# A mixer's output product in three float32r passes by token part, and the weights' low parts made on another engine

## The chip, the core and the metric

The kernel runs on one core of one Trainium2 chip. The time is that of the whole launch on the device, in microseconds (us). TensorE (PE) multiplies, VectorE (DVE), ScalarE (ACT) and GpSimd (POOL) work element by element, and SyncE (SP) issues most transfers.

## The reference, cut to what matters

Two layers' worth of mixing on 1024 prompt tokens and 8 sample tokens (1032 together), all in float32. The part that the change touches:

```python
proj = u @ w_in                                        # 56 tiles of 128 columns are made in the scan's turns
...
y, h_new = _ssd(xh, dt, A, Bm, Cm, h0)                 # scan over 8 chunks of 128 tokens, 8 groups of heads
...
yg = yg * lax.rsqrt(jnp.mean(jnp.square(yg), -1, keepdims=True) + RMS_EPS)
y_b = (yg.reshape(b, L, D_INNER) * ssm_norm_g).astype(x.dtype) @ w_ssm_out     # 2048 -> 1024
merged = jax.nn.sigmoid(gate_a) * y_a + jax.nn.sigmoid(gate_b) * y_b
```

A short convolution branch, the output projection and a mixture of experts follow.

## The kernel before

Everything is kept with features on the 128 partitions and tokens along the free dimension; 1032 tokens are three parts of 344 (`SUB`). A product can be made in two ways. Plain float32: one `matmul` call, which the profile shows as two records. Split: each operand is divided into a high part (a copy in the type float32r) and a low part (the rest), and three float32r matmuls are summed: high x high, high x low, low x high. In `projection` the weights' high part is made by ScalarE (`high`, L961) and the low part by GpSimd (`low`, L801), for 128 x 1024 weights at a time, in three rotating buffers (`pair_hi`, `pair_lo`) from six load slots (`wslot`).

**The turns.** Turn g makes six tiles of the input projection for group g (18 subturns `sub(s)`, each 24 matmuls) while the scan of group g - 1 runs between them: after subturn 0 `tails`, after every odd subturn up to 15 chunk c = s // 2: `outputs(c)` (L2061 to L2067), `scores(c + 1)`, and `rms(c - 1)` (L2075), the mean of squares over the group's features. The eight sample tokens are the ninth chunk; their mean is `rms(8)` after subturn 17. For each chunk VectorE takes up the state (`carry`, L1495 to L1501), gates (`gate`, L1517 and L1520), makes the next chunk's operands (`operands`, L1467 to L1488, the last of which releases `outputs`), and applies the norm (`apply`, L1528). Between chunks it does half convolutions (`conv`, L1447 to L1455) and the samples' states (L1540 to L1568). ScalarE copies subturns out of PSUM (L1045) and makes the exponentials (L1005, L1009) and the norm's root (`rms_side`, a Ln at L1021 and an Exp at L1023, each with a table load). GpSimd makes the low parts, two `diag_turn` products a turn (L810), and stores the normed rows to `yb_dram` once `normed` has counted the group's nine chunks.

Each engine runs its own list in program order; waits are on semaphores. `unit_high` counts high parts, `unit_split` low parts, `proj_done` and `raw_ready` subturns made and copied, `yb_done` finished output tiles.

**The output product.** After the last group, SP reads yb back from `yb_dram` into two areas and loads the weights in 512 KB halves. `out_tile(h)` makes output tile h for all three token parts at once, in plain float32 (L2158), from the loaded weights and rows. ScalarE has put the gate through a sigmoid (L1114) and VectorE multiplies it in (L1617). Then the short convolution's products start; GpSimd alone makes both parts of their weights (`split`, L830 and L832).

Of the kernel before, what the change touches and what calls it, by code (L numbers as in the profile page):

```python
# [99 lines left out]
def build(nc, t, o):  # L100
# [3 lines left out]
    with ctx:  # L104
# [20 lines left out]
        with ExitStack() as moe:  # L125
            x_parts = moe.enter_context(nc.sbuf_tensor("x_parts", [P, 6 * D], F32R))
            moe.enter_context(nc.sbuf_tensor("below_we_parts", [P, S0 - 6 * D], F32))
            we_parts = moe.enter_context(nc.sbuf_tensor("we_parts", [P, V2 - S0 + 4 * D], F32R))
        u_hi_f = ctx.enter_context(nc.sbuf_tensor("u_hi", [P, PR0], F32R))
# [31 lines left out]
        yb = [arena[:, x:x + KD * TOK].rearrange("p (k t) -> p k t", k=KD) for x in (PR0, V2)]  # L161
# [100 lines left out]
        w_hi, w_lo = zip(*[tile_parts(f) for f in (w_even, w_odd)])  # L262
# [206 lines left out]
        def _(sp):  # L469
# [75 lines left out]
            def turn(g, ssd, units=range(6)):  # L545
# [8 lines left out]
                for u in units:  # L554
                    if (g, u) != (GROUPS, 3):
                        sp.wait_ge(unit_split, g * 6 + (u + 1))
                    if g < GROUPS - 1:
                        load_unit(u, group_cols(g + 1)[u])
                    elif g == GROUPS - 1 or u < 2:
                        load_unit(u, COL_GB + (6 * (g - GROUPS + 1) + u) * P)  # L560
                    elif u != 3:
                        load_out((u - 2) // 2, (0, 1, 1, 0)[u - 2])
# [47 lines left out]
            sp.wait_ge(unit_split, 56)  # L610
            load_out(0, 1)
# [164 lines left out]
        def _(pool):  # L776
# [1168 lines left out]
        def _(pe):  # L1945
# [78 lines left out]
            def turn(g, steps=range(18)):  # L2024
# [62 lines left out]
                for s in steps:  # L2087
# [24 lines left out]
                    if s == 17:  # L2112
                        rms(8)
# [298 lines left out]
```

## Time and profile before

| what | value |
|---|---|
| median of 3 runs | 2590.13 us (2589.63 to 2591.99) |
| the profiled execution's own time | 2590.1 us |
| its span (first to last instruction) | 2588.3 us |
| mean granted TensorE clock | 0.968 of full speed |
| TensorE busy | 2411.2 us, 93% |
| VectorE, ScalarE, GpSimd busy | 1621.9, 1154.2, 488.5 us |

The span is what the trace covers; 1.8 us lie around it. A busy share is an average over stages, so a stage has to be read by itself. Matmul records overlap: a record's own duration is longer than the distance to the next, and the time of many is the stage's length over their count.

### The profile page before, as it was taken

The page shows a single profiled execution, that of the slowest core. Times are in us where ns is not written, and L with a number is a line of the kernel's source. Part 1 is how long each engine was busy: PE and PEld are TensorE (multiplying, and loading weights), DVE is VectorE, ACT ScalarE, POOL GpSimd, SP SyncE. Part 2 cuts the span into 40 slices and gives each one's busy share as a digit, 9 for nine tenths or more (in the row PEclk, how much of TensorE's full clock was granted, in tenths as well). Part 3 has the DMA queues.
Part 4 walks back from the last instruction along what each step waited for, and adds up shares of the span by engine and source line. Part 5 has one row for each costly group of instructions (what it writes and reads, how often), then busy time and mean ns, then how long its engine had stood idle before and what let it go on. Part 6 is the DMA issues. An engine that isn't in the chain of part 4 may idle for free.

```text
span 2588.3 us, 32569 instructions
## 1 busy us (share of the span) xinstructions
PE 2411.2 (93%) x13088; PEld 1995.2 (77%) x13088; DVE 1621.9 (63%) x2534; ACT 1154.2 (45%) x1445; POOL 488.5 (19%) x309
## 2 busy tenths in 40 slices
PE   5999999999998999999999999999759999999975
PEld 3978888888888888666999988755348888888851
DVE  5369889898898881000223321147758988889869
ACT  2336776766767764000000000000128787878850
POOL 1112212212122120000434421100002222222210
PEclk8999999999999999999999999999869999999988
DMA  9372233223322414111111131131239999999963
GB/s 335 117 249 66 76 103 83 77 68 106 89 66 81 119 52 166 49 33 49 41 49 49 41 115 41 33 94 65 114 128 368 375 381 382 385 381 374 375 227 148
DMA packets 247321, 398.14 MB, mean 154 GB/s; under 512 B 18013, under 2 KB 168293, under 8 KB 244061
## 3 DMA queue, kind: packets, MB, share of 16 engines
q1 hardware_dynamic: 224194, 345.42, 39.2%
q0 software_dynamic: 14048, 34.39, 3.4%
q10 hardware_dynamic: 8928, 16.26, 2.0%
q8 instruction: 103, 1.69, 0.3%
q14 instruction: 48, 0.39, 0.0%
HBM read 365.30 MB, written 48.14 MB: 160 GB/s over the span
## 4 chain that ended last, share of the span: by engine, by line
PE 73%; DVE 16%; ACT 6%; issue 3%; DMA 2%; SPq 0%; ACTq 0%; POOLq 0%; DVEq 0%; POOL 0%
PE bank L2019 9%; PE bank L2158 9%; PE bank L2021 9%; PE bank L2020 8%; PE bank L2252 5%; PE bank L2298 5%; PE bank L2300 4%; PE bank L2299 4%; PE bank L2184 4%; DVE arena L1455 3%; PE bank L2316 2%; PE bank L2319 2%; PE bank L2320 2%; DVE arena L1543 1%; DVE arena L1520 1%
## 5 line engine op out<-in xcount | busy, mean ns | idle before, releaser
L2019 PE MATMUL bank<-u_hi,w_pairs 128*128 128x344 f32 x1344 | 447.4, 333 | 1.4 <-DVE u_lo L1357 1.4
L2021 PE MATMUL bank<-u_hi,w_pairs 128*128 128x344 f32 x1344 | 431.0, 321 | 0.0
L2020 PE MATMUL bank<-u_lo,w_pairs 128*128 128x344 f32 x1344 | 430.9, 321 | 0.0
L1745 DVE TENSOR_TENSOR we_parts<-u_whole,we_parts 128x2048 fp32r<-128x2048 f32 x129 | 295.8, 2293 | 62.6 <-ACT we_parts L1187 60.8
L2019 PEld LDWEIGHTS bank<-u_hi,w_pairs 128*128 128x128 f32 x1344 | 255.2, 190 | 12.2 <-issue 10.5
L1187 ACT ACTIVATE we_parts<-u_whole 128x2048 fp32r<-128x2048 f32 x129 | 247.7, 1920 | 37.9 <-PE bank L2316 24.6
L801 POOL TENSOR_TENSOR w_pairs<-arena,w_pairs 128x1024 fp32r<-128x1024 f32 x56 | 151.7, 2708 | 561.3 <-ACT w_pairs L961 561.1
L2020 PEld LDWEIGHTS bank<-u_lo,w_pairs 128*128 128x128 f32 x1344 | 254.6, 189 | 3.8 <-issue 3.8
L2021 PEld LDWEIGHTS bank<-u_hi,w_pairs 128*128 128x128 f32 x1344 | 254.2, 189 | 0.0
L2158 PE MATMUL bank<-arena 128*128 128x344 f32 x768 | 222.2, 452 | 0.0
L2298 PE MATMUL bank<-we_parts,x_parts 128*128 128x512 f32 x512 | 213.4, 417 | 3.7 <-DVE we_parts L1745 1.9
L2158 PEld LDWEIGHTS bank<-arena 128*128 128x128 f32 x768 | 145.9, 190 | 76.0
L2300 PE MATMUL bank<-we_parts,x_parts 128*128 128x512 f32 x512 | 201.8, 394 | 0.0
L2299 PE MATMUL bank<-we_parts,x_parts 128*128 128x512 f32 x512 | 200.9, 392 | 0.0
L888 POOL TENSOR_TENSOR arena<-arena 128x1 f32<-128x1 f32 x65 | 73.3, 1127 | 484.8 <-issue 435.8
L1455 DVE SCALAR_TENSOR_TENSOR arena<-arena 128x512 f32<-128x512 f32 (+3 forms) x192 | 158.9, 828 | 3.4
L2019 PE MATMUL bank<-u_hi,w_even 128*128 128x344 f32 x480 | 155.8, 325 | 2.3 <-DVE arena L1644 1.7
L1617 DVE TENSOR_TENSOR arena<-arena,bank 128x344 f32<-128x344 f32 x24 | 12.3, 513 | 229.6 <-PE bank L2158 229.6
L2020 PE MATMUL bank<-u_lo,w_even 128*128 128x344 f32 x480 | 153.3, 319 | 0.0
L2021 PE MATMUL bank<-u_hi,w_even 128*128 128x344 f32 x480 | 153.3, 319 | 0.0
L1745 DVE TENSOR_TENSOR we_parts<-arena,we_parts 128x2048 fp32r<-128x2048 f32 x65 | 148.4, 2283 | 0.5 <-ACT we_parts L1187 0.4
L1045 ACT ACTIVATE arena<-bank 128x344 f32<-128x344 f32 x168 | 74.4, 448 | 154.9 <-PE bank L2021 151.8
(346 smaller groups left out, 4877.7 us busy)
## 6 DMA issues: line engine op xcount, KB each, us to landing
u_whole<-in_w_moe_dram SPq DMA_DIRECT2D x128, 1024.0 KB, 7.8
arena<-in_w_moe_dram SPq DMA_DIRECT2D x64, 1024.0 KB, 7.9
arena<-in_w_in_dram SPq DMA_DIRECT2D x88, 512.0 KB, 5.4
arena<-in_w_ada_dram SPq DMA_DIRECT2D x24, 1024.0 KB, 7.0
arena<-cum_dram ACTq DMA_DIRECT2D x62, 256.0 KB, 3.2
yb_dram<-arena POOLq DMA_DIRECT2D x8, 1032.0 KB, 5.0
arena<-in_state_ssm_dram SPq DMA_DIRECT2D x16, 512.0 KB, 5.3
out_dram<-arena SPq DMA_DIRECT2D x16, 512.0 KB, 5.1
```

The source lines that it names most:

```text
L801: pool.tensor_tensor(pair_lo[u % 3], wslot[u], pair_hi[u % 3].bitcast(F32), ALU.subtract).then_inc(unit_split, 1)
L1187: act.activation(w_his[parts_of(n, j)], wraw[slot], ACT.Copy).then_inc(whi_ready, 1)
L1455: last = dve.scalar_tensor_tensor(dst[:, start:hi], src[:, start - back:hi - back], w(3 - back), dst[:, start:hi], ALU.mult, ALU.add)
L1745: dve.tensor_tensor(w_los[v], wraw[slot], w_his[v].bitcast(F32), ALU.subtract).then_inc(wlo_ready, 1)
L2019: pe.matmul(out, hi[:, k, :], u_hi[:, k, at], start=(k == 0), stop=False)
L2020: pe.matmul(out, hi[:, k, :], u_lo[:, k, at], start=False, stop=False)
L2021: last = pe.matmul(out, lo[:, k, :], u_hi[:, k, at], start=False, stop=(k == KD - 1))
L2158: last = pe.matmul(banks[first + part][:, 0:SUB], wslot[slot][:, k, :], yb[1 - half][:, k, part * SUB:(part + 1) * SUB], start=(half == 0 ...
L2252: last = pe.matmul(banks[2 * (i % 2) + half][0:rows, :], merged[:, k, i * P:i * P + rows], w_o[:, k, 512 * half:512 * half + 512], start=( ...
L2298: pe.matmul(out, xt_hi[b][:, at], w_his[v][:, cols], start=(kk == 0), stop=False)
L2299: pe.matmul(out, xt_hi[b][:, at], w_los[v][:, cols], start=False, stop=False)
L2300: last = pe.matmul(out, xt_lo[b][:, at], w_his[v][:, cols], start=False, stop=(kk == KD - 1))
```

## The change

It has three parts.

- The output product is made split, in three passes by token part: 24 tiles `out_tile(i)`, part i // 8, output tile i % 8. Each tile takes two halves of weights, so the weights are loaded three times (48 loads of 512 KB into slots 0 and 5, `load_out(m)`), each divided by ScalarE (`out_high(m)`) and VectorE (`out_low(m)`) into three buffers. The yb rows are loaded by part and half (`load_yb`, six loads), divided in eight steps a part (`yb_high`, `yb_low`) before the part's first tile. `load_yb(2, x)` stands on SP's list before `load_out(18)` and waits for part 0's eight tiles.
- In the turns VectorE makes the weights' low parts (48 of the 56), at fixed places of its list: after chunks 0, 2, 3, 5, 6 and at the scan's end. GpSimd makes the first eight as before.
- The samples' mean (`rms(8)` on TensorE and `rms_side(8)` on ScalarE) moves from subturn 17 to behind subturn 0 of the next turn.

Buffer declarations and counts that only follow from this are left out of the diff:

```diff
...
-            def load_out(h, half):
-                sp.dma_start(wslot[(2, 1, 5, 4)[2 * (h % 2) + half]], w_ssm_v[:, KD * (1 - half):KD * (2 - half),
-                                                                         h * P:(h + 1) * P]).then_inc(
-                    w_landed[(2, 1, 5, 4)[2 * (h % 2) + half]], 16)
+            def load_out(m):
+                h, half = m // 2 % KD, m % 2
+                if m >= 2:
+                    sp.wait_ge(unit_split, 56 + m - 1)
+                load(5 * half, w_ssm_v[:, KD * half:KD * (half + 1), h * P:(h + 1) * P])
+            def load_yb(part, x):
+                sp.dma_start(yb_raw[part % 2][x], yb_v[:, KD * x:KD * (x + 1), part * SUB:(part + 1) * SUB]).then_inc(
+                    yb_landed[x], 16)
...
-            sp.wait_ge(unit_split, 56)
-            load_out(0, 1)
+            sp.wait_ge(unit_split, 55)
+            load_out(0)
             sp.wait_ge(normed, 72)
             sp.wait_ge(hs_stored, 256)
             sp.wait_ge(pstate_stored, 128)
             yb_v = yb_dram.rearrange("k p t -> p k t")
             sp.wait_ge(stage_stored, 7 * 16)
-            sp.dma_start(yb[1][:, 0:6, :], yb_v[:, KD:KD + 6, :]).then_inc(yb_landed[1], 16)
+            load_yb(0, 0)
             sp.wait_ge(stage_stored, 8 * 16)
-            sp.dma_start(yb[1][:, 6:KD, :], yb_v[:, KD + 6:2 * KD, :]).then_inc(yb_landed[1], 16)
+            load_yb(0, 1)
+            load_yb(1, 0)
             sp.wait_ge(proj_done, 168)
-            sp.dma_start(yb[0], yb_v[:, 0:KD, :]).then_inc(yb_landed[0], 16)
-            for h in range(2, KD):
-                sp.wait_ge(yb_done, 3 * h - 3)
-                for half in range(2):
-                    load_out(h, half)
+            load_yb(1, 1)
+            for m in range(2, 48):
+                if m == 18:
+                    sp.wait_ge(yb_done, 8)
+                    for x in range(2):
+                        load_yb(2, x)
+                load_out(m)
...
-            sp.wait_ge(unit_split, 55)
+            sp.wait_ge(unit_split, 103)
             load_short(0, 0, 0)
-            sp.wait_ge(yb_done, 21)
+            sp.wait_ge(yb_done, 24)
             load_short(0, 0, 1)
...
             for g in range(1, GROUPS + 1):
-                low(g, 2)
-                low(g, 3)
                 diag_turn(g - 1, 0)
-                low(g, 4)
                 diag_turn(g - 1, 1)
-                low(g, 5)
-                for u in range(2):
-                    low(g + 1, u)
                 pool.wait_ge(pstate_stored, g * 16)
...
+                    if s == 0 and g >= 2:
+                        rms_side(8, gp - 1)
...
-                        if ssd:
-                            rms_side(8)
...
+            def out_high(m):
+                slot = 5 * (m % 2)
+                act.wait_ge(w_landed[slot], (144 if slot else 160) + 16 * (m // 2 + 1))
+                if m == 0:
+                    act.wait_ge(normed, 72)
+                    act.wait_ge(tail_stored, 768)
+                elif m == 1:
+                    act.wait_ge(unit_split, 53)
+                elif m == 2:
+                    act.wait_ge(unit_split, 56)
+                elif m % 2:
+                    act.wait_ge(proj_done, 168 + m // 2)
+                else:
+                    act.wait_ge(yb_done, m // 2 - 1)
+                act.activation(w_hi[m % 3], wslot[slot], ACT.Copy).then_inc(unit_high, 1)
+            def yb_high(part, n):
+                x, k = n // 4, 2 * (n % 4)
+                act.wait_ge(yb_landed[x], 16 * part + 16)
+                act.wait_ge(proj_done, 168)
+                if part:
+                    act.wait_ge(yb_done, 8 * part)
+                act.activation(yb_hi[x][:, k:k + 2, :], yb_raw[part % 2][x][:, k:k + 2, :], ACT.Copy).then_inc(u_hi_ready, 1)
+            for m in range(3):
+                out_high(m)
+            for n in range(8):
+                yb_high(0, n)
+            gate_b(0)
+            for i in range(3 * KD):
+                out_high(2 * i + 3) if 2 * i + 3 < 48 else None
+                if i % KD == KD - 1 and i + 1 < 3 * KD:
+                    for n in range(8):
+                        yb_high(i // KD + 1, n)
+                        if n == 3:
+                            out_high(2 * i + 4)
+                elif 2 * i + 4 < 48:
+                    out_high(2 * i + 4)
+                if i + 1 < KD:
+                    gate_b(i + 1)
...
+            def low(g, u):
+                dve.wait_ge(unit_high, g * 6 + (u + 1))
+                if (g, u) == (1, 2):
+                    dve.wait_ge(unit_split, 8)
+                dve.tensor_tensor(pair_lo[u % 3], wslot[u], pair_hi[u % 3].bitcast(F32),
+                                  ALU.subtract).then_inc(unit_split, 1)
...
+                    if c in (0, 2, 3, 5):
+                        low(g + 1, (2, 0, 3, 4, 0, 5)[c])
+                    if c == 6:
+                        low(g + 2, 0)
...
+                low(g + 2, 1)
...
+            def out_low(m):
+                dve.wait_ge(unit_high, 57 + m)
+                if m == 0:
+                    dve.wait_ge(unit_split, 56)
+                dve.tensor_tensor(w_lo[m % 3], wslot[5 * (m % 2)], w_hi[m % 3].bitcast(F32),
+                                  ALU.subtract).then_inc(unit_split, 1)
+            def yb_low(part, n):
+                x, k = n // 4, 2 * (n % 4)
+                at = slice(k, k + 2)
+                dve.wait_ge(u_hi_ready, 9 + 8 * part + n + 1)
+                dve.tensor_tensor(yb_lo[part % 2][x][:, at, :], yb_raw[part % 2][x][:, at, :],
+                                  yb_hi[x][:, at, :].bitcast(F32), ALU.subtract).then_inc(u_lo_ready, 1)
+            def merge_b(i):
+                part, h = i // KD, i % KD
                 dve.wait_ge(gsig_ready, h + 1)
-                for part in range(3):
-                    dve.wait_ge(yb_done, 3 * h + part + 1)
-                    m = merged_f[:, h * TOK + part * SUB:h * TOK + (part + 1) * SUB]
-                    dve.tensor_tensor(m, m, banks[(0 if h % 2 else 3) + part][:, 0:SUB], ALU.mult).then_inc(merged_b, 1)
+                dve.wait_ge(yb_done, i + 1)
+                m = merged_f[:, h * TOK + part * SUB:h * TOK + (part + 1) * SUB]
+                dve.tensor_tensor(m, m, banks[(i + 3) % 6][:, 0:SUB], ALU.mult).then_inc(merged_b, 1)
+            for m in range(3):
+                out_low(m)
+            for n in range(8):
+                yb_low(0, n)
+            for i in range(3 * KD):
+                if 2 * i + 3 < 48:
+                    out_low(2 * i + 3)
+                if i % KD == KD - 1 and i + 1 < 3 * KD:
+                    for n in range(8):
+                        yb_low(i // KD + 1, n)
+                        if n == 3:
+                            out_low(2 * i + 4)
+                elif 2 * i + 4 < 48:
+                    out_low(2 * i + 4)
+                merge_b(i)
...
+                    if s == 0 and g >= 2:
+                        rms(8, gp - 1)
...
-                    if s == 17:
-                        rms(8)
...
+            def out_tile(i):
+                part, h = i // KD, i % KD
+                out = banks[(i + 3) % 6][:, 0:SUB]
+                if i == 3:
+                    pe.wait_ge(raw_ready, 168)
+                if i >= 6:
+                    pe.wait_ge(merged_b, i - 5)
+                for x in range(2):
+                    m = 2 * i + x
+                    pe.wait_ge(unit_split, 57 + m)
+                    hi, lo = w_hi[m % 3], w_lo[m % 3]
+                    for k in range(KD):
+                        if h == 0 and k % 2 == 0:
+                            pe.wait_ge(u_lo_ready, 9 + 8 * part + 4 * x + k // 2 + 1)
+                        y_hi, y_lo = yb_hi[x][:, k, :], yb_lo[part % 2][x][:, k, :]
+                        pe.matmul(out, hi[:, k, :], y_hi, start=(x == 0 and k == 0), stop=False)
+                        pe.matmul(out, hi[:, k, :], y_lo, start=False, stop=False)
+                        last = pe.matmul(out, lo[:, k, :], y_hi, start=False, stop=(x == 1 and k == KD - 1))
+                    last.then_inc(yb_done if x else proj_done, 1)
+            for i in range(3 * KD):
+                out_tile(i)
```

## Rows read from the trace of the kernel before

**Rows 1.** The page's first part, TensorE's line: busy us, share, instructions.

```profile
PE 2411.2 (93%) x13088; PEld 1995.2 (77%) x13088; DVE 1621.9 (63%) x2534; ACT 1154.2 (45%) x1445; POOL 488.5 (19%) x309
```

**Rows 2.** Stages: us; PE, PEld, DVE, ACT, POOL busy (count); clock, DMA share, GB/s.

```profile
402.60:505.20 102.60, 95.86 (x660) 88.51 (x659) 89.74 (x196) 72.02 (x104) 20.88 (x9) 0.98 0.30 84
...
1010.00:1232.00 222.00, 222.00 (x770) 145.81 (x768) 11.80 (x23) 9.48 (x10) 4.23 (x2) 1.00 0.19 57
...
1245.00:1500.00 255.00, 255.00 (x1624) 254.49 (x1624) 82.85 (x69) 20.73 (x51) 107.12 (x46) 1.00 0.17 46
```

**Rows 3.** TensorE's timeline: start, us, instruction [idle before, releaser].

```profile
680.92 0.61 PE L2075 MATMUL bank<-arena 128*128 128x8 f32 x4 [2.11 <-ACT arena L1030]
...
691.41 0.70 PE L2061 MATMUL bank<-arena 128*128 128x256 f32 x2 [1.30 <-DVE arena L1488]
...
712.63 0.70 PE L2061 MATMUL bank<-arena 128*128 128x256 f32 x2 [1.46 <-DVE arena L1488]
...
726.62 0.70 PE L2061 MATMUL bank<-arena 128*128 128x256 f32 x2 [1.81 <-DVE arena L1488]
```

**Rows 4.** GpSimd's timeline in the same turn.

```profile
699.54 2.39 POOL L801 TENSOR_TENSOR w_pairs<-arena,w_pairs 128x1024 fp32r<-128x1024 f32 x1 [4.17 <-ACT w_pairs L961]
```

**Rows 5.** VectorE's timeline in the same turn.

```profile
680.79 0.61 DVE L1528 SCALAR_TENSOR_TENSOR arena<-arena 128x128 f32<-128x128 f32 x2 [3.10 <-ACT arena L1023]
...
689.87 0.69 DVE L1484 TENSOR_TENSOR arena<-arena 128x512 f32<-128x512 f32 x1 [3.05 <-ACT arena L1005]
...
692.75 0.42 DVE L1495 COPY arena<-bank 128x256 f32<-128x256 f32 x1 [1.11 <-PE bank L2064]
...
693.72 1.94 DVE L1520 TENSOR_TENSOR arena<-arena 128x256 f32<-128x256 f32 x1
...
699.54 2.93 DVE L1455 SCALAR_TENSOR_TENSOR arena<-arena 128x512 f32<-128x512 f32 x1
...
702.66 0.74 DVE L1455 SCALAR_TENSOR_TENSOR arena<-arena 128x512 f32<-128x512 f32 x1
...
718.71 2.58 DVE L1499 TENSOR_TENSOR arena<-arena 128x256 f32<-128x256 f32 x1
...
742.35 0.42 DVE L1499 TENSOR_TENSOR arena<-arena 128x256 f32<-128x256 f32 x1
...
752.15 2.63 DVE L1499 TENSOR_TENSOR arena<-arena 128x256 f32<-128x256 f32 x1 [1.32 <-PE bank L2067]
```

**Rows 6.** By tile, w_pairs and u_lo: ns min/median/max, first and last start.

```profile
L961 ACT ACTIVATE w_pairs<-arena x56: 1040/1050/1065, 45.9 to 982.4; 128x1024 fp32r<-128x1024 f32 x56
...
L801 POOL TENSOR_TENSOR w_pairs<-arena,w_pairs x56: 2350/2396/4407, 48.7 to 983.5; 128x1024 fp32r<-128x1024 f32 x56
...
L1357 DVE TENSOR_TENSOR u_lo<-u_whole,u_hi x9: 224/1225/1227, 58.7 to 104.7; 128x1024 fp32r<-128x1024 f32 x8, 128x64 fp32r<-128x64 f32 x1
```

**Rows 7.** Loads: line L531 (512 KB each), then two yb loads with KB, us.

```profile
DMA to landing us min/median/max: 3.6/5.0/7.0
...
arena<-yb_dram SPq DMA_DIRECT2D x1, 4128.0 KB, 12.5
...
arena<-yb_dram SPq DMA_DIRECT2D x1, 1032.0 KB, 6.0
```

**Rows 8.** Stages around a restart of TensorE, columns as in rows 2.

```profile
1905.00:1910.00 5.00, 0.00 (x0) 0.00 (x0) 1.52 (x1) 0.00 (x0) 3.39 (x2) 0.50 0.49 143
...
1920.00:1925.00 5.00, 5.00 (x18) 3.98 (x18) 0.00 (x0) 0.00 (x0) 0.00 (x0) 0.78 0.08 32
```

**Rows 9.** ScalarE's timeline at the turn's end.

```profile
681.48 1.28 ACT L1021 ACT_TABLE_LOAD   x1 [0.28 <-DVE arena L1528]
...
684.58 1.28 ACT L987 ACT_TABLE_LOAD   x1
...
689.21 0.63 ACT L1005 ACTIVATE arena<-arena 128x512 f32<-128x512 f32 x1
...
690.32 0.46 ACT L1045 ACTIVATE arena<-bank 128x344 f32<-128x344 f32 x1
```

More of the change, by code:

```diff
@@ L128, in build @@
             we_parts = moe.enter_context(nc.sbuf_tensor("we_parts", [P, V2 - S0 + 4 * D], F32R))
+        YH = KD * SUB
+        with ExitStack() as out_b:
+            out_b.enter_context(nc.sbuf_tensor("below_yb_left", [P, PR0], F32))
+            yb_left = [out_b.enter_context(nc.sbuf_tensor(f"yb_left{x}", [P, YH], F32R)) for x in range(3)]
+            out_b.enter_context(nc.sbuf_tensor("below_w_third", [P, D], F32))
+            w_third = out_b.enter_context(nc.sbuf_tensor("w_third", [P, 2 * D], F32R))
+            out_b.enter_context(nc.sbuf_tensor("below_yb_right", [P, V2 - W0 - 3 * D], F32))
+            yb_right = [out_b.enter_context(nc.sbuf_tensor(f"yb_right{x}", [P, YH], F32R)) for x in range(3)]
         u_hi_f = ctx.enter_context(nc.sbuf_tensor("u_hi", [P, PR0], F32R))
@@ L160, in build, with by_k @@
         yst = arena[:, YST0:YST0 + 2 * TOK].rearrange("p (j t) -> p j t", j=2)
-        yb = [arena[:, x:x + KD * TOK].rearrange("p (k t) -> p k t", k=KD) for x in (PR0, V2)]
+        def by_k(f):
+            return f.rearrange("p (k t) -> p k t", k=KD)
+        yb_hi = [by_k(yb_left[x][:, :]) for x in range(2)]
+        yb_lo = [[by_k(yb_right[0][:, :]), by_k(yb_right[1][:, :])], [by_k(yb_right[2][:, :]), by_k(yb_left[2][:, :])]]
+        yb_raw = [[by_k(arena[:, x:x + YH]) for x in xs] for xs in ((V2, V2 + YH), (V2 + 2 * YH, PR0 + 2 * YH))]
         wslot = [arena[:, W0 + u * D:W0 + (u + 1) * D].rearrange("p (k c) -> p k c", k=KD) for u in range(6)]
@@ L261, in build @@
         pair_hi, pair_lo = zip(*[tile_parts(w_pairs[:, 2 * D * v:2 * D * v + 2 * D]) for v in range(3)])
-        w_hi, w_lo = zip(*[tile_parts(f) for f in (w_even, w_odd)])
+        w_hi, w_lo = zip(*[tile_parts(f) for f in (w_even, w_odd, w_third)])
         merged_f = arena[:, S0:V2]
@@ L560, in turn @@
                         load_unit(u, COL_GB + (6 * (g - GROUPS + 1) + u) * P)
[L561 to L562 removed]
+                    elif u == 5:
+                        load_out(1)
                     if ssd and u == 1:
@@ L842, in split_short @@
                 for v in range(6):
-                    pool.wait_ge(w_landed[v % 3], i * 32 + ((160, 224, 208)[v % 3] + 16 * (v // 3 + 1)))
+                    pool.wait_ge(w_landed[v % 3], i * 32 + ((544, 160, 144)[v % 3] + 16 * (v // 3 + 1)))
                     if first and v == 0:
-                        pool.wait_ge(normed, 72)
-                        pool.wait_ge(tail_stored, 768)
+                        pool.wait_ge(yb_done, 23)
                     elif first and v == 1:
@@ L1013, in e_side, with rms_side @@
                         act.dma_start(cumb[c % 2], chunk_sums(gp * 8 + (c + 2))).then_inc(cum_landed[c % 2], 16)
-                def rms_side(c):
+                def rms_side(c, gp=gp):
                     w = P if c < 8 else NS
@@ L1109, in _, with gate_b @@
             turn(GROUPS + 1, range(6))
-            for h in range(KD):
+            def out_high(m):
[20 more added lines that the diff above has]
+                act.activation(yb_hi[x][:, k:k + 2, :], yb_raw[part % 2][x][:, k:k + 2, :], ACT.Copy).then_inc(u_hi_ready, 1)
+            def gate_b(h):
                 act.wait_ge(raw_ready, max(162, 147 + 3 * h))
@@ L2069, in outputs, with rms @@
                     last.then_inc(y_ready, 1)
-                def rms(c):
+                def rms(c, gp=gp):
                     w = P if c < 8 else NS
@@ L2143, in _ @@
             turn(GROUPS + 1, range(6))
-            def out_tile(h):
-                first = 0 if h % 2 else 3
-                for half in range(2):
-                    pe.wait_ge(yb_landed[1 - half], 16 if half else 32)
-                    slot = (2, 1, 5, 4)[2 * (h % 2) + half]
-                    pe.wait_ge(w_landed[slot], (160 if slot == 1 else 144) + 16 * (h // 2 + 1))
-                    for part in range(3):
-                        if half == 0 and h == 1:
-                            pe.wait_ge(raw_ready, 168)
-                        if half == 0 and h > 1:
-                            pe.wait_ge(merged_b, 3 * (h - 2) + part + 1)
-                        for k in range(KD):
-                            last = pe.matmul(banks[first + part][:, 0:SUB], wslot[slot][:, k, :],
-                                             yb[1 - half][:, k, part * SUB:(part + 1) * SUB],
-                                             start=(half == 0 and k == 0), stop=(half == 1 and k == KD - 1))
-                        if half == 1:
-                            last.then_inc(yb_done, 1)
@@ L2164, in _ @@
-            for h in range(KD):
-                out_tile(h)
+            def out_tile(i):
[17 more added lines that the diff above has]
+                    last.then_inc(yb_done if x else proj_done, 1)
```

10 lines of the change are left out of this document (4 added, 6 removed).

## The prediction

> **What bounds the kernel now.** The page's engine row comes first: TensorE is busy for 93% of the span [rows 1], so time can only be won where it waits or where its work gets shorter. The table by stage shows both places [rows 2]. One turn of the scan stage lasts 102.6 us, and TensorE is busy for 95.86 of it: 6.74 us are waits. VectorE is busy for 89.74 us of the same turn, so it has little room. The output product fills 222.0 us at 100% TensorE: 768 records of plain float32, two for each of 384 products, 0.578 us a product. The stage after it runs three-pass products of the same size without a gap: 1624 matmuls in 255.0 us, 0.157 us each, 0.471 us for three.
>
> Next, TensorE's own timeline shows where its 6.74 us lie [rows 3]: 2.11 us before the samples' mean, `rms(8)`, then 1.30, 1.46 and 1.81 us before `outputs(0)`, `(2)` and `(3)`, each released by VectorE's L1488. So within a turn VectorE's chain sets the pace. The timelines of GpSimd and VectorE, laid side by side, show what makes that chain long [rows 4, 5]. Wherever GpSimd runs a `low` (L801), VectorE's next operation with two inputs from the arena lasts until GpSimd is done: L1455 2.93 us against 0.74, L1499 2.58 against 0.42, and L1520, of the same 128 x 256, 1.94. A turn has four such holds: 1.5, 2.2, 2.2 and, at 752.15, 2.2 us again: 8.1 us. The other two lows fall where VectorE waits or reads PSUM.
>
> **The product itself.** 384 x 3 = 1152 matmuls at 0.157 us are 180.9 us against 222.0 [rows 2]: **-41.1 us** if its operands arrive.
>
> **What feeds it.** The 16 loads of 512 KB become 48, each followed by a high part on ScalarE (1.05 us) and a low part on VectorE; the nearest row for that is u_lo's, 1.225 us for the same 1024 columns and type [rows 6]. Two slots alternate, so per tile of 7.54 us of matmuls one slot needs a load (median 5.0 us, shortest 3.6 [rows 7]), 1.05, 1.225 and some 0.2 of hand-over: 7.5 us at the median. That just holds, because three weight buffers lie between it and TensorE. ScalarE has two high parts and a sigmoid of 1032 columns a tile (some 3.2 us by the 1.05 row), VectorE two low parts and a multiply (some 3 us): both covered.
>
> *Start.* Today the product follows the projection at once. Afterwards ScalarE's list is: last copy (0.45), `out_high` 0, 1, 2, and only then the first `yb_high`. `out_high(2)` needs the second load of slot 0, and SP issues that after `out_low(0)`: 0.45 + 1.05 + 1.23 + 0.2 = 2.9 us after the projection's end. On SP's queue it stands behind the last yb load (1376 KB, issued at 0.1). The yb rows give a slope of (12.5 - 6.0) us / 3096 KB = 2.1 us per 1024 KB [rows 7]; Alone the load would land between 2.9 + 3.6 and 2.9 + 5.0; I put it at 7.0 us. Then 1.05, a `yb_high` of 688 columns (about 0.71 by the 1.05 row), `out_low(2)` and `yb_low` behind it (1.23 + 0.82, partly overlapped): matmuls begin 10.2 us late. Bounds: 5.7 (the load is there in time) to 13. **+10.2.**
>
> *Second token part.* `yb_high` waits for the whole first part, so tile 8 starts 0.05 + 0.71 + 0.82 = **1.6** us late. SP, at load 18, waits for the same moment and issues two yb loads (2752 KB) ahead of it. Off the same slope the pair lands after about 9.5 us, load 18 at 11. Behind `out_high(18)` on ScalarE wait `yb_high` 4 to 7, and behind `out_low(18)` on VectorE their low parts, which the second half of tile 8 needs: 11 + 1.05 + 1.23 + 0.8 = 14.1, where that half would start at 5.4: **+8.7** (bounds 0 and 10). *Third part:* no yb load is in the way; 1.6 + 0.6 = **+2.2**.
>
> *Clock.* After an idle stretch the granted clock shows 0.50, that is 1.2 GHz, and comes back within the first slices of steady matmuls (0.78 in the slice from 1920) [rows 8]. Two gaps of 9 to 10 us at some 4 us of half speed each: **+4** (bounds 0 and 8). The Trainium skill's "TensorE: Matmul & The Clock Gate", section "HAM oscillation — how this bites in real kernels", speaks against this change: waits for data between bursts of matmuls put the array back to half clock each time, and work without gaps is better. By that rule all four gaps would pay, +8 in place of +4. The trace agrees in kind, with 0.50 after idle stretches.
>
> *End.* The short convolution's second weight is loaded only after the product's last tile (before: three tiles ahead): load 5.0, then GpSimd's split of two operations, at most 2 x 2.4 us by L801; the first weight's three subs run 72 x 0.157 = 11.3 us. Covered by 1.5 us; without that cover what exceeds 11.3 would show. Stage sum: -41.1 + 10.2 + 1.6 + 8.7 + 2.2 + 4 = **-14.4 us**.
>
> **The turns.** I follow VectorE's chain through one turn, later (+) or earlier (-) than in the rows [rows 3, 5, 9]. Six lows of 1.23 us join it; the four holds leave it. The samples' mean leaves the turn's end: TensorE's 2.11 us wait goes, and ScalarE's `rms_side(8)` (681.21 to 684.58, 3.4 us with its two table loads) moves behind the next turn's first copy and high part. Let chunk 7 start 1.0 late (where the walk settles). `apply(7)`: +1.0. `low` of unit 1 stands before `operands(0)`: today that chain is ready at 689.87 - 3.05 = 686.8, so it is at 689.0; ScalarE's L1005, 3.4 earlier, no longer holds L1484 (it waited 3.05 at 689.87). So L1484 and `outputs(0)`: -0.9, and TensorE, free 2.11 sooner, waits 2.5 us there. Now `apply(8)` waits for the moved `rms_side(8)`: e_side, copy 0.44, high 1.05, 3.1 for the Ln and Exp: `carry(0)`, before at 692.75, comes at +1.7. Two holds go (-1.5, -2.2), one low comes: `carry(1)` and `outputs(2)` -0.8. The third hold goes: VectorE -3.0 at `outputs(3)`, so the 1.81 us wait goes and TensorE is at -2.6. Two lows: `carry(4)` -0.5. At `carry(5)` VectorE had waited 1.32 us for TensorE and then been held 2.2; both are gone, two lows come, and chunk 7 starts 1.0 late again against TensorE's -2.6. So **-2.6 us** a turn, eight turns **-21 us**. Bounds: +5.2, if the holds lay in slack (a rival, below), 0, if the lows cost what the holds give (7.35 against 8.1), and -6.7, all of TensorE's waits.
>
> GpSimd keeps `diag_turn` (L810), which goes on holding VectorE. SP's next loads wait for the lows as before, in the same sequence, and a slot's load has a whole turn. GpSimd's yb store waits for the samples' `normed`, which comes some 2 us later; it must have landed by `apply(0)`, two chunks on, some 17 us after `carry(0)`: covered.
>
> By the Trainium skill's "SBUF — State Buffer", section "Who interferes with whom", a VectorE instruction with two SBUF inputs and a GpSimd instruction that reads SBUF exclude each other for the whole of an instruction. If all six lows held VectorE so, removing them would give 6 x 2.4 - 7.35 = 7.0 us a turn. The trace shows four holds out of six, 8.1 us, so the sum goes by 8.1.
>
> **Sum.** -14.4 - 21 = -35.4 against the profiled execution's 2590.1 us (span 2588.3, 1.8 around it); the median, 2590.13, is the same. **2555 us.**
>
> **Rivals.** *Turns give nothing* (13%): ScalarE's longer way to `carry(0)` (+1.7) and the six lows eat up the holds. For it: 7.35 against 8.1; against it: the 2.11 us wait vanishes in any case. 2590 - 14 = 2576. *Loads arrive in time* (13%): slots and yb interleave on the queue, so neither 8.7 nor 4 nor part of the 10.2 is paid: 2555 - 17 = 2538. *Feed-bound product* (8%): with loads at 6.3 us in place of 4.9 the slot's loop is 8.8 us, 1.2 more than a tile, 24 times: 2585. *Slower than before* (6%): VectorE becomes the bound of the turns, because the holds lay in slack: then a turn gains 7.35 and loses only 2.11, +5.2, +42 in eight, 2618. It decides from +1.8 us a turn on; against it speaks that TensorE's waits in the rows end on L1488 right behind the holds. *Every low held VectorE* (5%): the turns fall to TensorE's own 95.86 us, -54: 2590 - 14 - 54 = 2522; that is what the SBUF rule, taken whole, would do.
>
> **How the numbers follow.** My forecast has 55%, with its own range 2545 to 2566. With the first two rivals 81%: the range is 2536 to 2577. A difference of 0.2% (5 us) is about what a measurement of this kernel can tell. Forecast, first two rivals and the last are faster, and half of the feed-bound case: 90%; 4% within; 6% slower.
>
> **What would show it.** Right: a turn of about 100 us, no long L1499, L1520 or L1455 except beside L810, a 2 to 3 us wait before `outputs(0)` and none before `outputs(3)`; product stage of some 207 us with gaps of about 10 us at its start and 8 to 9 us inside tile 8. Wrong: a wait for `out_low` in every tile, a turn above 102.6 us, or no gap in tile 8.

## The result, and the profile after

The changed kernel takes 2560.39 us (median of four, 2560.16 to 2563.51) against 2590.14 (2589.63 to 2591.99): a ratio of 0.9887, 95% interval 0.9873 to 0.9901, some 30 us less. The forecast was 2555. The profiled execution is the slowest of the four, 2563.51 us, span 2561.8, so the profiled pair differs by 26.6 us, the medians by 29.8. In the page's first part TensorE is busy 37 us less than in [rows 1] with 384 records more:

```profile
PE 2373.9 (93%) x13472; PEld 2032.9 (79%) x13472; DVE 1693.4 (66%) x2654; ACT 1219.7 (48%) x1517; POOL 357.9 (14%) x261
```

The same stages as in [rows 2], one turn and the product, columns as there:

```profile
604.98:704.86 99.88, 94.53 (x660) 87.08 (x660) 88.96 (x203) 71.85 (x105) 4.55 (x4) 1.00 0.31 87
1005.47:1206.00 200.53, 187.62 (x1152) 186.57 (x1152) 82.78 (x91) 70.60 (x75) 4.28 (x2) 0.95 0.45 133
```

To compare kernels I cut the span at three points: the start of the first turn's state decay on VectorE (L1543 before, L1599 after), the end of the projection's last matmul, and the first matmul of the short convolution. Before, they lie at 203.51, 1010.25 and 1232.93, after at 204.78, 992.25 and 1206.67. The turns fell from 806.7 to 787.5 us (-19.3), the product with what leads up to it from 222.7 to 214.4 (-8.3); ahead of the first point 1.3 was lost, and behind the last nothing changed (1355.4 and 1355.1).

**In the turns.** TensorE's timeline over one period of 99.88 us, the waits that it names, to be held against [rows 3]:

```profile
615.34 0.70 PE L2163 MATMUL bank<-arena 128*128 128x256 f32 x2 [0.33 <-DVE arena L1544]
638.48 0.70 PE L2163 MATMUL bank<-arena 128*128 128x256 f32 x2 [0.74 <-DVE arena L1544]
665.82 0.71 PE L2177 MATMUL bank<-arena 128*128 128x128 f32 x4 [0.76 <-ACT arena L1043]
681.48 0.70 PE L2163 MATMUL bank<-arena 128*128 128x256 f32 x2 [2.06 <-DVE arena L1544]
...
702.70 0.70 PE L2163 MATMUL bank<-arena 128*128 128x256 f32 x2 [1.47 <-DVE arena L1544]
```

`outputs(0)` (681.48) now waits 2.06 us and `outputs(3)` (615.34) 0.33. `outputs(2)` waits 1.47 (702.70), as much as before, in this turn and two others; in the four turns in which the granted clock falls behind `outputs(0)` it doesn't wait (last section). VectorE's timeline shows why, against [rows 5]: the low part (L1631) costs 1.22 us, the state's multiply behind it (L1555, before L1499 with up to 2.63) takes its 0.42, and at the turn's end (here one turn earlier) two operations wait for ScalarE's root (the Exp at L1036), `apply(7)` for 3.10 and `apply(8)` for 3.69 us. One hold stands out, of an operation that [rows 5] doesn't have: four `tensor_scalar` in 2.16 us (they take 0.87 elsewhere), beside GpSimd's L830.

```profile
572.98 0.61 DVE L1584 SCALAR_TENSOR_TENSOR arena<-arena 128x128 f32<-128x128 f32 x2 [3.10 <-ACT arena L1036]
...
585.23 0.36 DVE L1584 SCALAR_TENSOR_TENSOR arena<-arena 128x8 f32<-128x8 f32 x2 [3.69 <-ACT arena L1036]
...
611.72 2.16 DVE L1533 TENSOR_SCALAR arena<-arena 128x128 f32<-128x128 f32 x4
...
620.64 1.22 DVE L1631 TENSOR_TENSOR w_pairs<-arena,w_pairs 128x1024 fp32r<-128x1024 f32 x1
621.78 0.42 DVE L1555 TENSOR_TENSOR arena<-arena 128x256 f32<-128x256 f32 x1
```

```profile
611.31 1.90 POOL L830 TENSOR_TENSOR arena<-arena 128x1024 f32<-128x1024 f32 x1 [4.49 <-PE bank L2183]
```

**At the product's start.** The timeline of all engines: GpSimd's last yb store (L840), SP's loads (L550 yb, L540 weights), ScalarE's third high part, TensorE's first matmul.

```profile
976.93 0.37 SPq L550 DMA_DIRECT2D arena<-yb_dram  x1
...
977.82 0.76 POOL L840 DMA_DIRECT2D yb_dram<-arena  x1 [65.00 <-DVE arena L1584]
...
986.53 0.99 SPq L550 DMA_DIRECT2D arena<-yb_dram  x2
...
992.28 0.36 SPq L550 DMA_DIRECT2D arena<-yb_dram  x1
...
994.97 0.37 SPq L540 DMA_DIRECT2D arena<-in_w_ssm_out_dram  x1
...
1002.22 1.06 ACT L1139 ACTIVATE w_third<-arena 128x1024 fp32r<-128x1024 f32 x1 [7.59 <-DMA arena<-in_w_ssm_out_dram]
1003.18 5.43 ACT L1148 ACTIVATE yb_left<-arena 128x688 fp32r<-128x688 f32 x8
...
1005.47 0.62 PE L2263 MATMUL bank<-yb_left,w_even 128*128 128x344 f32 x1 [13.22 <-DVE yb_right L1694]
```

Read it backwards. TensorE starts 13.22 us late on the first yb low part; that followed ScalarE's high parts (1003.18); these stood on ScalarE's list behind `out_high(2)`, which sat 7.59 us until load 2 had landed. SP had issued that load at 994.97, and 7.2 us passed, because yb loads of 1376 KB were in the queue ahead of it: of the three issued from 986.53 on the first had landed (992.83), the others landed only at 996.60 and 1000.39. And SP issued those only when the last yb store had landed, 8.7 us after 977.82.

**Inside tile 8 and at the third part**, the same view:

```profile
1067.42 0.99 SPq L550 DMA_DIRECT2D arena<-yb_dram  x2
...
1069.34 0.39 PE L2263 MATMUL bank<-yb_left,w_odd 128*128 128x344 f32 x1 [1.95 <-DVE yb_right L1694]
...
1080.65 1.06 ACT L1139 ACTIVATE w_even<-arena 128x1024 fp32r<-128x1024 f32 x1 [10.37 <-DMA arena<-in_w_ssm_out_dram]
...
1083.90 0.62 PE L2263 MATMUL bank<-yb_left,w_third 128*128 128x344 f32 x1 [9.00 <-DVE yb_left L1694]
...
1144.04 0.39 PE L2263 MATMUL bank<-yb_left,w_third 128*128 128x344 f32 x1 [1.95 <-DVE yb_right L1694]
```

Behind each of the four gaps the granted clock falls. The windows that begin with the first matmul after each gap, columns as in [rows 2]; the clock is the third figure from the end, to be held against [rows 8]:

```profile
1005.47:1013.00 7.53, 7.53 (x38) 7.53 (x39) 6.16 (x8) 6.56 (x8) 0.00 (x0) 0.78 0.24 72
1069.34:1076.00 6.66, 5.56 (x24) 5.27 (x24) 2.21 (x3) 0.95 (x2) 0.00 (x0) 0.74 1.05 379
1083.90:1091.00 7.10, 7.10 (x35) 7.10 (x36) 4.12 (x6) 2.49 (x3) 0.00 (x0) 0.76 0.51 148
1144.04:1151.00 6.96, 6.96 (x34) 6.96 (x35) 6.96 (x10) 5.63 (x8) 0.00 (x0) 0.75 0.27 79
```

The loads, from the page's DMA part, against [rows 7] (KB each, median us from issue to landing), and the low part by its line, against [rows 6]:

```profile
arena<-in_w_ssm_out_dram SPq DMA_DIRECT2D x48, 512.0 KB, 3.9
...
arena<-yb_dram SPq DMA_DIRECT2D x6, 1376.0 KB, 8.6
```

```profile
L1631 DVE TENSOR_TENSOR w_pairs<-arena,w_pairs x48: 1216/1221/1222, 196.3 to 970.3; 128x1024 fp32r<-128x1024 f32 x48
```

### The profile page after: what moved, and what is told of

It reads as the page before. It is cut to its first block, busy times and chain, and to the rows that moved or that the text cites. A ratio compares the mean times of both kernels' runs of the same rounds, so it can differ in the third digit from the quotient of the medians.

```text
span 2561.8 us, 33615 instructions
## 1 busy us (share of the span) xinstructions
PE 2373.9 (93%) x13472; PEld 2032.9 (79%) x13472; DVE 1693.4 (66%) x2654; ACT 1219.7 (48%) x1517; POOL 357.9 (14%) x261
## 4 chain that ended last, share of the span: by engine, by line
PE 61%; DVE 28%; ACT 5%; issue 3%; DMA 2%; SPq 0%; ACTq 0%; POOLq 0%; POOL 0%; DVEq 0%
PE bank L2121 6%; PE bank L2123 6%; PE bank L2122 6%; PE bank L2356 5%; PE bank L2402 5%; PE bank L2404 4%; PE bank L2403 4%; PE bank L2288 4%; DVE arena L1511 4%; PE bank L2263 2%; PE bank L2264 2%; PE bank L2265 2%; DVE arena L1533 2%; PE bank L2420 2%; PE bank L2423 2%
## 5 line engine op out<-in xcount | busy, mean ns | idle before, releaser
L2121 PEld LDWEIGHTS bank<-u_hi,w_pairs 128*128 128x128 f32 x1344 | 256.2, 191 | 12.2 <-issue 10.5
L1511 DVE SCALAR_TENSOR_TENSOR arena<-arena 128x512 f32<-128x512 f32 (+3 forms) x192 | 143.6, 748 | 3.4
L2356 PE MATMUL bank<-arena 128*128 128x512 f32 (+1 forms) x288 | 125.0, 593 | 1.2 <-DVE arena L1761 1.2
L1243 ACT ACTIVATE we_parts<-arena 128x2048 fp32r<-128x2048 f32 x65 | 124.2, 1910 | 0.0
L2402 PEld LDWEIGHTS bank<-we_parts,x_parts 128*128 128x128 f32 x512 | 96.8, 189 | 33.6 <-DVE x_parts L1957 13.3
```

Of the source, the lines that this page charges most:

```text
L1243: act.activation(w_his[parts_of(n, j)], wraw[slot], ACT.Copy).then_inc(whi_ready, 1)
L1511: last = dve.scalar_tensor_tensor(dst[:, start:hi], src[:, start - back:hi - back], w(3 - back), dst[:, start:hi], ALU.mult, ALU.add)
L2121: pe.matmul(out, hi[:, k, :], u_hi[:, k, at], start=(k == 0), stop=False)
L2356: last = pe.matmul(banks[2 * (i % 2) + half][0:rows, :], merged[:, k, i * P:i * P + rows], w_o[:, k, 512 * half:512 * half + 512], start=( ...
L2402: pe.matmul(out, xt_hi[b][:, at], w_his[v][:, cols], start=(kk == 0), stop=False)
```

## The experiments

All start from the changed kernel. "Turns" and "product" are the two stretches between the three points, from one profiled execution each; the ratio is to runs of the kernel before on the same chip. On the three chips of these runs the kernel before took 2589.4 (first four below the changed kernel), 2591.4 (next four) and 2590.5 us (best, best2), so medians of different chips compare to 1 or 2 us.

| run | median, us | ratio, 95% interval | turns | product |
|---|---|---|---|---|
| changed kernel | 2560.4 | 0.9887 (0.9873 to 0.9901) | 787.5 | 214.4 |
| product_only | 2578.7 | 0.9953 (0.9937 to 0.9970) | 806.6 | 212.5 |
| lows_only | 2562.6 | 0.9895 (0.9878 to 0.9911) | 789.3 | 212.6 |
| mean_only | 2579.3 | 0.9959 (0.9945 to 0.9973) | 805.5 | 214.8 |
| late_yb2 | 2549.4 | 0.9845 (0.9829 to 0.9862) | 787.1 | 203.5 |
| yb1_behind | 2555.6 | 0.9866 (0.9849 to 0.9882) | 787.1 | 211.0 |
| yb_first | 2551.1 | 0.9851 (0.9834 to 0.9867) | 787.1 | 206.5 |
| last_mean | 2559.9 (one run) | none | 787.8 | 213.7 |
| apply7_later | 2551.5 | 0.9852 (0.9835 to 0.9868) | 778.0 | 214.1 |
| best | 2531.4 | 0.9773 (0.9760 to 0.9787) | 777.9 | 194.8 |
| best2 | 2531.7 | 0.9772 (0.9758 to 0.9785) | 778.7 | 194.6 |

The product's column doesn't show one gap alone. In mean_only, yb1_behind, yb_first and last_mean the second gap of tile 8 is 10.5 to 10.6 us in place of 9.0, and the clock costs 1.1 to 2.0 us less (see the part on the clock below).

### The turns taken apart: product_only, lows_only, mean_only

Two edits, each undone by itself (lows_only, mean_only) and both together (product_only).

```diff
 # low parts back on GpSimd, off VectorE's list: mean_only, product_only
...
                 diag_turn(g - 1, 0)
+                low(g, 4)
                 diag_turn(g - 1, 1)
+                low(g, 5)
...
 # samples' mean back at the turn's end: lows_only, product_only (ScalarE's rms_side(8) in the same way)
-                    if s == 0 and g >= 2:
-                        rms(8, gp - 1)
...
+                    if s == 17:
+                        rms(8)
```

> The changed kernel with its turns put back: GpSimd makes the weights' low parts and the samples' mean stands at the turn's end, as before; only the output product differs from the kernel before. Theory (the turns gave 2.67 us each, and the two halves of the change don't touch one another): a turn of 102.5 us, the product stage as in the changed kernel (214 us from the projection's end to the next stage, with gaps of 13 and 9 us), and 2560.4 + 8 x 2.67 = 2582 us (2579 to 2583). Rival (the product's new loads or GpSimd's freed time are what made the turns shorter): a turn of about 100 us and 2561 us.

> The changed kernel with the samples' mean put back at the turn's end, low parts still on VectorE. Theory (VectorE's chain sets the pace; the holds and the mean's wait act in one chain): the waits before outputs(2) and (3) stay away, the 2.1 us wait before the mean comes back, and the turn lies between, 100.5 to 101.5 us; 2566 to 2575 us. Rival 1 (the mean alone gave the gain): 102.5 us a turn, 2582 us. Rival 2 (the holds alone gave it): 99.9 us a turn, 2560 us.

> The changed kernel with the low parts put back on GpSimd, the samples' mean still one turn later. Theory (one chain): the holds come back at carry(0) to carry(5), and carry(0) now also waits for ScalarE's moved rms_side(8), so what the mean's wait gave is lost again before outputs(2) and (3): a turn of 102.0 to 104 us, 2578 to 2595 us. Rival 1 (the mean alone gave the gain): 99.9 to 100.4 us a turn, 2560 to 2565 us. Rival 2 (the holds alone): 102.5 us a turn, 2582 us.

product_only came out at 2578.7 us, its turns at 806.6: those of before, to 0.1 us. So the product's half leaves the turns alone, and by itself it is worth 11 us. Moving the low parts gave 17.3 us in the turns (806.6 to 789.3). Moving the mean gave 1.1 without the other edit and 1.8 with it. mean_only came out where the theory of one chain had it (2579.3 us, in its 2578 to 2595), but its second rival, 2582, lies there too. For lows_only the theory was too dear (2566 to 2575); 2562.6 is near the second rival's 2560, that the holds alone gave the gain.

The mean's move only shifts a wait. In lows_only TensorE's timeline has 2.45 us before the mean at the turn's end:

```profile
673.30 0.61 PE L2177 MATMUL bank<-arena 128*128 128x8 f32 x4 [2.45 <-ACT arena L1043]
```

In the changed kernel that wait is gone and 2.06 us stand before `outputs(0)`. In mean_only, where the holds are back, the first of them has grown from 1.94 us [rows 5] to 3.15 (VectorE, first fence), and `outputs(1)`, which waited for nothing before, waits 1.79 us (TensorE, second fence):

```profile
692.85 3.15 DVE L1582 TENSOR_TENSOR arena<-arena 128x256 f32<-128x256 f32 x1
```

```profile
687.96 0.70 PE L2164 MATMUL bank<-arena 128*128 128x256 f32 x2 [0.60 <-DVE arena L1550]
699.29 0.70 PE L2164 MATMUL bank<-arena 128*128 128x256 f32 x2 [1.79 <-DVE arena L1550]
```

The product's column holds a second finding. With the mean in its old place it is 212.5 and 212.6 us and the gap at the start 11.27 and 11.22; with the mean moved 214.4 and 214.8, gap 13.22 and 13.24. So the mean's move takes back at the product's start the 1.8 us that it gives in the turns: 789.3 + 212.6 against 787.5 + 214.4. In this one place the two halves of the change do touch.

### Where those 2 us come from: last_mean

```diff
 # TensorE; ScalarE's rms_side(8) in the same way
-                    if s == 0 and g >= 2:
+                    if s == 0 and 2 <= g <= GROUPS:
                         rms(8, gp - 1)
...
+                    if s == 17 and g == GROUPS:
+                        rms(8)
```

> The changed kernel with the samples' mean of the last scan turn alone put back at that turn's end; the others stay one turn later. Theory (the moved mean delays the last yb store, which SP's yb loads wait for, and these stand ahead of load 2): the loads go out some 2 us earlier against the projection's end, the gap at the start falls from 13.2 to about 11.2 us, and the projection ends 0 to 2 us later; a time between 2558 and 2561 us. Rival (the 2 us between the gaps seen so far are chance): gap 13 us.

The gap is 11.73 us, 1.5 less than in the changed kernel, and the turns are 0.3 longer. The yb store goes out 18.4 us before the projection's end, and SP's next yb loads 8.3 us before it; in the changed kernel it is 14.4 and 5.7 us. lows_only's timeline shows the same order as last_mean, 18.4 and 8.5 us before the projection's end at 993.97:

```profile
975.55 0.77 POOL L840 DMA_DIRECT2D yb_dram<-arena  x1 [61.11 <-DVE arena L1584]
...
985.42 0.99 SPq L550 DMA_DIRECT2D arena<-yb_dram  x2
...
1005.19 0.63 PE L2263 MATMUL bank<-yb_left,w_even 128*128 128x344 f32 x1 [11.22 <-DVE yb_right L1694]
```

### The start: yb1_behind, yb_first

yb1_behind takes the second part's yb loads out of load 2's way. yb_first leaves the loads and turns the order on ScalarE and VectorE (and counts the second part's loads on other semaphores).

```diff
 # yb1_behind, SP
-            load_yb(1, 0)
-            sp.wait_ge(proj_done, 168)
-            load_yb(1, 1)
             for m in range(2, 48):
+                if m == 4:
+                    sp.wait_ge(proj_done, 168)
+                    for x in range(2):
+                        load_yb(1, x)
...
 # yb_first, ScalarE; VectorE's out_low and yb_low in the same way
-            for m in range(3):
+            for m in range(2):
                 out_high(m)
             for n in range(8):
                 yb_high(0, n)
+            out_high(2)
```

> The changed kernel with both yb loads of the second token part issued after weight load 3, in place of ahead of weight load 2; ScalarE's order as in the change. Theory (load 2 was late because up to 2752 KB stood ahead of it): load 2 lands about 5 us after its issue, not 7.2, the gap at the product's start falls from 13.2 to 10 or 11 us, and the time to 2557 to 2558 us. Rival (the load took that long by itself, or the chain hangs on something else): gap 13 us, 2560 us.

> The changed kernel with ScalarE's and VectorE's order turned at the product's start: the first token part's eight high and low parts come before the third weight's, which waits for load 2; the second part's yb loads count on two semaphores of their own. Theory (the start waits for load 2 only through ScalarE's order): first matmul at out_low(1), 0.45 + 2 x 1.05 + 1.23 + 0.8 = 4.6 us after the projection, gap 4.6 to 5.5 in place of 13.2; load 2 is still in time for tile 1; 2560.4 - 8 = 2552 us (2550 to 2554). Rival (the yb load of the second half lands no sooner than load 2): a gap of 3 to 6 us inside tile 0, 2555 to 2558 us.

Both theories held for the gaps; yb1_behind's time, 2555.6 us, is 1.4 us under its range. In yb1_behind load 2, issued at 992.41, is there 3.9 us later, and the gap is 9.91 us; in yb_first load 2 comes as late as ever (ScalarE waits for it at 1000.55), but nothing waits for ScalarE there, and the gap is 4.76. yb1_behind's timeline:

```profile
996.35 1.06 ACT L1140 ACTIVATE w_third<-arena 128x1024 fp32r<-128x1024 f32 x1 [4.28 <-DMA arena<-in_w_ssm_out_dram]
...
999.60 0.63 PE L2264 MATMUL bank<-yb_left,w_even 128*128 128x344 f32 x1 [9.91 <-DVE yb_right L1695]
```

yb_first's:

```profile
991.32 5.43 ACT L1148 ACTIVATE yb_left<-arena 128x688 fp32r<-128x688 f32 x8
...
993.79 0.62 PE L2265 MATMUL bank<-yb_left,w_even 128*128 128x344 f32 x1 [4.76 <-DVE yb_right L1695]
...
1000.55 1.06 ACT L1139 ACTIVATE w_third<-arena 128x1024 fp32r<-128x1024 f32 x1 [3.80 <-DMA arena<-in_w_ssm_out_dram]
```

### Tile 8: late_yb2

```diff
-                if m == 18:
-                    sp.wait_ge(yb_done, 8)
-                    for x in range(2):
-                        load_yb(2, x)
                 load_out(m)
+                if m in (20, 24):
+                    load_yb(2, (m - 20) // 4)
```

> The changed kernel with the third token part's two loads of 1376 KB issued after weight loads 20 and 24, in place of both ahead of load 18. Theory (load 18 was late only because these two stood ahead of it): the 9.0 us gap in the second half of tile 8 goes, and with it the half clock behind it, some 2 us: 2560.4 - 11 = 2549 us (2547 to 2552), no new gap above 1 us. Rival (the queue is simply full, so that another weight load is late instead): a gap of 2 to 9 us at tile 10 or 12, 2552 to 2560 us.

11.0 us less, as the theory had it: the second gap of tile 8 is gone, with none above 0.3 us in its place. Load 18 is now there when ScalarE comes to it (1068.02). A later load is still late, as the rival said, by 3.76 us on ScalarE at 1096.43, but three weight buffers lie between it and TensorE, which doesn't wait:

```profile
1068.02 1.04 ACT L1137 ACTIVATE w_even<-arena 128x1024 fp32r<-128x1024 f32 x1
...
1096.43 1.06 ACT L1137 ACTIVATE w_odd<-arena 128x1024 fp32r<-128x1024 f32 x1 [3.76 <-DMA arena<-in_w_ssm_out_dram]
```

### What outputs(0) waits for: apply7_later

```diff
                 operands(g, 0)
                 if g:
+                    apply(g - 1, 7)
                     apply(g - 1, 8)
...
-                apply(g, 7)
                 dve.wait_ge(ht_ready, g + 1)
...
+            apply(GROUPS - 1, 7)
             apply(GROUPS - 1, 8)
```

> The changed kernel with VectorE's apply(7) moved behind operands(0) of the next turn, so that its 3.1 us wait for ScalarE's rms_side(7) no longer stands ahead of outputs(0). Theory (the 2.06 us wait before outputs(0) comes through that wait): outputs(0) is ready some 1.4 us sooner, then bound by ScalarE's Exp of the cumulative sums; a turn of 98.5 us, seven times 1.4: 2551 us (2549 to 2554). Rival (what TensorE gains there it waits for later, since carry(0) still stands behind the moved rms_side(8)): a turn of 99.9 us, 2559 to 2561 us.

2551.5 us, and 787.5 - 778.0 = 9.5 us in the turns. TensorE's wait before `outputs(0)` falls from 2.06 to 0.71, and as the theory had it, ScalarE's Exp (L1018) now ends last: VectorE's L1540 waits 2.29 us for it. Nothing comes back: a steady turn takes 98.5 us, 1.35 less, and `outputs(2)` waits the 1.47 that it waits in the changed kernel's turns at full clock. No stretch at clock 0.50 is left in the turns. VectorE's timeline, then TensorE's:

```profile
669.84 0.69 DVE L1540 TENSOR_TENSOR arena<-arena 128x512 f32<-128x512 f32 x1 [2.29 <-ACT arena L1018]
```

```profile
671.38 0.70 PE L2164 MATMUL bank<-arena 128*128 128x256 f32 x2 [0.71 <-DVE arena L1544]
...
692.62 0.70 PE L2164 MATMUL bank<-arena 128*128 128x256 f32 x2 [1.47 <-DVE arena L1544]
```

### All together: best, best2

best is yb_first, late_yb2 and apply7_later in one kernel, best2 adds yb1_behind and last_mean; the diffs are those above.

> The changed kernel with three of the edits above together: high parts of the first token part ahead of the third weight's, the third part's yb loads after weight loads 20 and 24, and apply(7) behind operands(0). Theory (the three waits are separate): the gains add, 11.0 + 9.3 + 8.9 = 29.2 us, 2560.4 - 29.2 = 2531 us (2528 to 2535), a turn of 98.6 us, a product stage of about 195 us with gaps of 4.8 and twice 1.95 us. Rival (with the start moved ahead by 8 us the weight loads no longer keep up with the tiles): waits for load 4 to 8 in tiles 2 to 4, a stage of 198 to 204 us, 2534 to 2542 us.

> As the kernel with the three edits, and two more: the second token part's yb loads after weight load 3, and the last turn's samples' mean back at its own turn's end. Theory (once the start no longer waits for load 2, nothing at the start waits for these two): the same time within 2 us of the kernel with three edits, and a gap of 4.8 us at the start. Rival (the queue still paces the first tiles): 3 to 6 us faster than that kernel.

best takes 2531.4 us where the sum of the three gave 2531: the waits were separate. It is 29 us faster than the changed kernel and 59 faster than the one before. best2 is the same: once the start no longer waits for load 2, neither what stands ahead of it nor the moved mean costs anything. The product stage of best with 5 us of the next, columns as in [rows 2]: 190.14 us of 195.00 busy at clock 0.98.

```profile
985.00:1180.00 195.00, 190.14 (x1185) 189.10 (x1185) 84.12 (x93) 71.41 (x76) 6.23 (x4) 0.98 0.52 154
```

## Why the prediction was right, and where its sizes were off

The time lies in the forecast's own range, 2545 to 2566, 5.4 us above its value. The mechanisms were the right ones in the main; of the terms:

**The product itself**, -41.1: right. Three passes at 0.157 us a matmul hold where the clock is 1.00 (1100 to 1140 us: 257 records in 40.00 us).

**The start**, +10.2, measured 13.2; this is the term that was mis-sized most. The place was right: `out_high(2)` waits for load 2 with every `yb_high` behind it, and SP issues the load 2.7 us after the projection's end (forecast 2.9). The landing, "I put it at 7.0 us", was at 10.0 (1002.22 - 992.25). I reckoned with one yb load ahead of it and next to no time for that one; two were still under way when it was issued. 1.5 (last_mean) to 2.0 us (lows_only) of the 3 come from the moved mean: the turns' part says of the yb store that it is "covered", since it need only have landed by `apply(0)`. That is so for seven groups. Behind the last group there is no `apply(0)`; there SP's yb loads wait for the store, and load 2 waits behind these. last_mean, lows_only and product_only show it.

**The second part**, +1.6 and +8.7: measured 1.95 and 9.00, by the mechanism stated; late_yb2 removes the second by the order on SP's list alone. That 8.7 was so near is in part luck. From the end of tile 7 at 1067.39 load 18 took 13.2 us (forecast 11), but the first half of tile 8 also ended later, after 7.5 us (forecast 5.4), as the clock had fallen. **The third**, +2.2: 1.95.

**The clock**, +4, measured 6.7: the product takes 200.5 us from first to last matmul, less 12.9 of gaps 187.6, against 180.9. I priced two gaps; the four windows above show 0.74 to 0.78 behind every one, so each costs some 7 us x 0.24 = 1.7. That all four paid is no rule. In the profiles of the changed kernel and its ten variants the clock fell behind each of the 19 gaps of 4.76 us or more, but behind only 11 of the 22 of 1.95 us; what decides it no run shows. best's two, columns as in [rows 2]:

```profile
1049.29:1056.00 6.71, 6.42 (x40) 6.17 (x41) 6.71 (x9) 5.51 (x8) 0.00 (x0) 1.00 0.33 97
1112.15:1119.00 6.85, 6.85 (x34) 6.85 (x35) 6.85 (x10) 5.62 (x8) 0.00 (x0) 0.75 0.27 79
```

Nor does each fall lengthen the stage. Where the clock stays up behind tile 8's first gap (mean_only, yb1_behind, yb_first, last_mean), its first half is done sooner and waits the longer for load 18: a second gap of 10.5 to 10.6 us in place of 9.0. The Trainium skill's "TensorE: Matmul & The Clock Gate", section "HAM oscillation — how this bites in real kernels", describes a kernel whose waits for loads, longer than the two short gaps here, put it back to half clock each time. Taken for all four gaps, as the prediction did, that gives 8, nearer to 6.7 than my 4, but the short gaps bear it out only half of the time.

**The end**: covered, as forecast. The convolution's first matmul waits 0.68 us for VectorE; before it waited 0.60.

So the stage gave -8.3 in place of -14.4: 3.0 at the start, 2.7 of clock and some tenths.

**The turns**, -21, measured -19.3. In steady turns the period fell from 102.6 to 99.9, -2.7 where the forecast had -2.6; over all intervals between turns the mean is -2.4. The 2 to 3 us before `outputs(0)` are there (2.06), and almost none are left before `outputs(3)` (0.33). What the walk has no term for is the clock: it starts from the turn of [rows 3], which holds a stretch at 0.50, and against the one whole turn of before without such a stretch (101.0 us, last section) only 1.1 us were won. Which edit earns it the text left open, and its rival "turns give nothing" set the mean's 2.11 us down as won "in any case". They weren't: all of mean_only's turns together are 1.1 us shorter than product_only's, and eight times 2.11 would be 16.9. The low parts' move gives the gain.

The two terms make -27.6, that is 2562.5; the profiled execution took 2563.5. What is left up to the median is of the size by which the start of the first turn differs between executions whose work up to there is all but the same: 201.5 to 207.7 us in the profiles of these kernels.

## What to carry to other kernels

A store or load that is covered in every pass of a loop has to be looked at once more behind the last pass, where another reader waits for it. In this split product the first operands of a part cost more than the steady feed: two orders on the lists of SP and ScalarE cost here 20 of the 41 us that the faster matmuls gave, and both were won back without any new work. An edit that removes a wait pays only as far as what ends the next wait on the same chain comes earlier too: moving the samples' mean moved its 2 us to the next instruction that VectorE releases, while the holds, which lay on VectorE's own chain, were real time.

## What the runs showed of the hardware that was not expected

- A wait of 2 us in a busy stage can cost nearly as much again in clock, or nothing. In the turn of [rows 3] the 1.81 us before `outputs(3)` were followed by a stretch at 0.50, that is 1.2 GHz (first line below, columns as in [rows 2]). Of the seven whole turns of the kernel before one has no such stretch (second line): it takes 101.02 us, the others 102.5 to 102.6, so there the stretch costs 1.5 us (product_only has one such turn too, 100.96 us). In the changed kernel four of the seven waits of 2.06 us before `outputs(0)` are followed by one, and those turns are as long as their neighbours: 99.86 us at 0.98 (third line), 99.88 at 1.00 (the turn shown in the section on the result). `outputs(2)` then finds VectorE done and doesn't wait; at full clock it waits 1.47 us. So in the turn shown half of the 2.7 us won are waits (102.60 - 95.86 = 6.74 us [rows 2], after 99.88 - 94.53 = 5.35) and half are the same 660 records in less busy time; in the turns with the stretch, 95.98 us busy, all of it is waits.

```profile
728.00:730.00 2.00, 2.00 (x15) 1.67 (x13) 1.93 (x3) 0.84 (x2) 0.00 (x0) 0.50 0.01 2
...
306.12:407.14 101.02, 94.28 (x660) 87.09 (x660) 89.62 (x196) 72.03 (x105) 20.97 (x10) 1.00 0.31 86
...
505.11:604.97 99.86, 95.98 (x660) 88.44 (x660) 88.94 (x202) 71.96 (x105) 4.55 (x4) 0.98 0.31 87
```

- VectorE's `tensor_scalar` on 128 x 128 float32, with one tensor input, was held too: 2.16 us for four against 0.87, beside a GpSimd operation of 1.90 us. The Trainium skill's "SBUF — State Buffer", section "Who interferes with whom", counts that operation among those that can take the shared pair of ports; the trace agrees.
